# Second mixer of a two-block network: one weight low part behind each decay level on GpSimd, both decay mergings on VectorE

## The diff under test

The merging of `hg` (once per level, eight in all) leaves GpSimd and is done by VectorE directly ahead of the merging of `hf`. It waits until GpSimd has scaled the level's keys with the old `hg`, and GpSimd's key scaling waits for the merged `hg`. GpSimd's low parts of the projection tiles, which stood in groups of three, one, none, one, one, one, none, one behind the levels, stand one behind each level.

```diff
             def level(n):
                 b = ALL[n]
-                g, f, k = pairs_of(hg, b), pairs_of(hf, b), pairs_of(hk, b)
+                g, k = pairs_of(hg, b), pairs_of(hk, b)
                 if n:
...
+                    pool.wait_ge(g_merged, n)
                     pool.tensor_tensor(kk[:, :, 0, :], k[:, :, 0, :], g[:, :, 0, :], ALU.mult).then_inc(k_scaled, 1)
-                if n < len(ALL) - 1:
-                    if n:
-                        pool.wait_ge(f_merged, n)
-                    pool.tensor_tensor(g[:, :, 0, :], g[:, :, 0, :],
-                                       f[:, :, 1, b - 1:b].to_broadcast([P, HG * T // (2 * b), b]),
-                                       ALU.mult).then_inc(g_merged, 1)
-                    pool.wait_ge(g_merged, n + 1)
...
             lo(S_PAIRED + 1)
-            level(1)
-            for s in range(S_PAIRED + 2, S_PAIRED + 5):
-                lo(s)
-            level(2)
-            lo(S_PAIRED + 5)
-            level(3)
-            level(4)
-            lo(S_PAIRED + 6)
-            level(5)
-            lo(S_PAIRED + 7)
-            level(6)
-            lo(S_GH)
-            level(7)
-            level(8)
-            lo(S_GH + 1)
-            for s in range(S_GH + 2, S_OUT2 + 1):
+            for n in range(1, len(ALL)):
+                level(n)
+                lo(S_PAIRED + 1 + n)
+            for s in range(S_PAIRED + 1 + len(ALL), S_OUT2 + 1):
                 lo(s)
...
             def merge_decays(n):
 
                 b = ALL[n]
+                f, g = pairs_of(hf, b), pairs_of(hg, b)
+                if n:
+                    dve.wait_ge(k_scaled, n)
+                    dve.wait_ge(g_merged, n)
+                else:
+                    dve.wait_ge(f_ready, 2 * HG)
+                    dve.wait_ge(setup2, 1)
+                dve.tensor_tensor(g[:, :, 0, :], g[:, :, 0, :],
+                                  f[:, :, 1, b - 1:b].to_broadcast([P, HG * T // (2 * b), b]),
+                                  ALU.mult).then_inc(g_merged, 1)
                 dve.wait_ge(g_merged, n + 1)
-                f = pairs_of(hf, b)
                 dve.tensor_tensor(f[:, :, 1, :], f[:, :, 1, :],
```

## What the kernel has to compute

```
f = lower_bound + (1 - lower_bound) * sigmoid(f_logit)
kf = 1 - f
bc = cumsum(log(f))                      # along the tokens
scores[t, s] = sum_k q[t, k] * exp(bc[t, k] - bc[s, k]) * kf[s, k]    # s <= t
o_intra = scores @ v                     # plus the carried state of earlier chunks
```

## Baseline

| before | |
|---|---|
| median of 3 runs | 1349.33 us |
| profiled execution, own time | 1349.32 us |
| its span | 1347.3 us |
| TensorE matmul (PE) busy | 1332.8 us (99%) |
| VectorE (DVE) busy | 858.4 us (64%) |
| ScalarE (ACT) busy | 624.0 us (46%) |
| GpSimd (POOL) busy | 658.8 us (49%) |
| granted TensorE clock, mean | 0.997 |
| low parts L926 on POOL | 210, 488.8 us |

### Its profile

The page is one execution under the profiler, slowest core; times in us unless marked ns, Lnnn a source line. Parts: engine busy times, 40 slices in busy tenths (PEclk is TensorE's granted clock), DMA queues, the critical chain, the costliest instruction groups (busy, mean ns, idle before and its releaser), DMA issues.

```text
span 1347.3 us, 21993 instructions
## 1 busy us (share of the span) xinstructions
PE 1332.8 (99%) x8268; PEld 1136.6 (84%) x8268; DVE 858.4 (64%) x1682; ACT 624.0 (46%) x1097; POOL 658.8 (49%) x369
## 2 busy tenths in 40 slices
PE   8999999999999999999999998999999999999998
PEld 7878888888998888888889976788998889888887
DVE  5898876456778676767897978724579544531222
ACT  7236566464354445453223435674354554542222
POOL 7555232126264444444553489633364776654441
PEclk9999999999999999999999999999999999999999
DMA  7931121115535444445663232121242233253221
GB/s 217 227 102 41 55 63 49 32 33 172 172 99 167 142 150 153 146 136 156 207 207 108 93 94 64 33 63 39 88 157 94 84 104 108 81 194 103 86 87 63
DMA packets 188903, 150.59 MB, mean 112 GB/s; under 512 B 21625, under 2 KB 186723, under 8 KB 188304
## 3 DMA queue, kind: packets, MB, share of 16 engines
q1 hardware_dynamic: 187104, 148.78, 36.0%
q10 hardware_dynamic: 1200, 0.36, 0.1%
q0 software_dynamic: 512, 0.25, 0.1%
HBM read 145.18 MB, written 4.19 MB: 111 GB/s over the span
## 4 chain that ended last, share of the span: by engine, by line
PE 89%; POOL 5%; DVE 3%; issue 1%; ACT 1%; DMA 1%; SPq 0%; DVEq 0%; POOLq 0%; ACTq 0%
PE ps L2650 27%; PE ps L2651 26%; PE ps L2652 26%; POOL w_lo L926 3%; PE ps L2844 2%; PE ps L2900 1%; PE ps L2929 1%; POOL hg L746 1%; PE ps L3132 1%; DMA x_in<-in_x 1%; DVE qd L2303 0%; POOL kd_odd L742 0%; PE ps L3176 0%; PE ps L3161 0%; PE ps L3105 0%
## 5 line engine op out<-in xcount | busy, mean ns | idle before, releaser
L926 POOL TENSOR_TENSOR w_lo<-raw,w_hi 128x1024 fp32r<-128x1024 f32 (+2 forms) x210 | 488.8, 2332 | 572.9 <-ACT w_hi L1033 439.9
L2650 PE MATMUL ps<-h_hi,w_hi 128*128 128x512 f32 (+1 forms) x1308 | 479.4, 367 | 0.1
L2651 PE MATMUL ps<-h_lo,w_hi 128*128 128x512 f32 (+1 forms) x1308 | 474.9, 363 | 0.0
L2652 PE MATMUL ps<-h_hi,w_lo 128*128 128x512 f32 (+1 forms) x1308 | 474.2, 363 | 0.0
L2650 PEld LDWEIGHTS ps<-h_hi,w_hi 128*128 128x128 f32 x1308 | 247.8, 189 | 41.7 <-issue 4.7
L2652 PEld LDWEIGHTS ps<-h_hi,w_lo 128*128 128x128 f32 x1308 | 247.7, 189 | 38.9
L2651 PEld LDWEIGHTS ps<-h_lo,w_hi 128*128 128x128 f32 x1308 | 248.0, 190 | 35.8
L1033 ACT ACTIVATE w_hi<-raw 128x1024 fp32r<-128x1024 f32 (+2 forms) x166 | 164.7, 995 | 244.4 <-PE ps L2652 231.0
L2650 PE MATMUL ps<-g_hi,w_hi 128*128 128x512 f32 (+1 forms) x394 | 144.9, 368 | 0.0
L2652 PE MATMUL ps<-g_hi,w_lo 128*128 128x512 f32 (+1 forms) x394 | 144.4, 366 | 0.0
L2651 PE MATMUL ps<-g_lo,w_hi 128*128 128x512 f32 (+1 forms) x394 | 144.3, 366 | 0.0
(11 more groups left out here) (408 smaller groups left out, 1997.2 us busy)
## 6 DMA issues: line engine op xcount, KB each, us to landing
ada<-in_ada_w SPq DMA_DIRECT2D x48, 512.0 KB, 3.7
raw<-in_ffn_w_up SPq DMA_DIRECT2D x22, 1024.0 KB, 4.9
raw<-in_w_up SPq DMA_DIRECT2D x22, 1024.0 KB, 5.0
raw<-in_w_in SPq DMA_DIRECT2D x21, 1024.0 KB, 5.1
raw<-in_ffn_w_down SPq DMA_DIRECT2D x8, 896.0 KB, 5.8
raw<-in_w_down SPq DMA_DIRECT2D x8, 896.0 KB, 5.2
raw<-in_w_in SPq DMA_DIRECT2D x16, 256.0 KB, 3.7
raw<-in_w_out SPq DMA_DIRECT2D x4, 1024.0 KB, 5.0
```

Of the source, the lines that this page charges most:

```text
L926: pool.tensor_tensor(w_lo[slot % 4][:, 0:nk, :], part[:, :, slot % 2 * P:(slot % 2 + 1) * P], w_hi[slot % 4][:, 0:nk, :].bitcast(F32), ALU ...
L2650: pe.matmul(out_ap, w, x, start=first, stop=False, **kw)
L2651: pe.matmul(out_ap, w, xl, start=False, stop=False, **kw)
L2652: return pe.matmul(out_ap, wl, x, start=False, stop=last, **kw)
```

## Measured

Change in run time: +0.24%.

The changed kernel takes 1352.63 us (median of 13 runs) against 1349.33 us before. The ratio is 1.0024, 95% interval 1.0015 to 1.0033, that is 3.2 us slower (2.0 to 4.5 us).

The account below looks back on a forecast made before the run. The prediction took TensorE to be busy nearly throughout, so only its gaps in the second mixer could move the time: 1349.3 + 3 (first two levels) + 2 (middle levels) - 2 (late keys) = 1352.3 us, within 1346 to 1358 us.

Parts of the forecast that it names:

- The hold of a level: VectorE's time per level after the change: about 1.2 + 1.2 + 2.4 + 1.1 = 5.9 us, as one level took before.
- 3 us of waits: Net loss in the second mixer: 3 us at the first two levels, plus 2 in the middle, minus 2 at late keys.
- Nothing is won where VectorE had waited for GpSimd: Levels where VectorE had waited stay at 5.9 us; where it had not, 1 to 2 us are lost.
- The first levels lose 3 us: First two levels, where VectorE had not waited and step 0's reciprocals had hardly any slack: 3 us lost.
- About 2 us lost in the middle levels: Middle levels of the second mixer: about 2 us more lost, beyond the 3 us of the first two levels.
- 2 us won at the late keys: TensorE's 2.54 us wait before the level-3 chunk, for keys GpSimd made late: 2 us won back as keys come sooner.
- The way to the other side: VectorE ahead of GpSimd in all three products: level costs 3.6 us, both TensorE gaps close, about 1345 us; faster by over 0.2%: 0.2.
- the late reciprocals: VectorE's extra product per level, 1.22 us undisturbed, stands ahead of the reciprocals, behind which ScalarE and TensorE's transposes wait.

## Review

### Why the prediction was right

The forecast was 1352.3 us, slower; 1352.6 us was measured. The main cause is the one it named: VectorE was given one more 128x1024 product per level, and GpSimd's key scaling, released by that product, takes turns with VectorE's remaining ones. The hold of a level is the time from VectorE's first product, or its wait for GpSimd ahead of it, to the end of its query scaling; over the eight levels it grew from 38.8 to 45.2 us. With the whole change kept and only the key scaling moved behind VectorE's three products, the hold was 39.0 us, the kernel took 0.9982 of the time before in place of 1.0024, and TensorE's idle time between 800 and 880 us fell from 7.8 to 4.4 us (5.5 before). So the extra product as such (1.22 us) is bearable; the product with the turns is not.

That the time came within 0.4 us of the forecast is in part luck. Between the two profiled executions TensorE's idle time in the stretch grew by 2.2 us only, where the forecast adds up 3 us of waits; 0.7 us more is a shift ahead of the changed work, which differs from execution to execution. The mean granted clock over all runs was lower as well, 0.9961 after and 0.9972 before, about 1.5 us by estimate; the forecast has no term for it.

**The hold of a level.** The prediction added up 5.9 us from two undisturbed merges (1.2 us each), GpSimd's key scaling (2.4 us) and the rest of the query scaling (1.1 us); measured were 5.8 us at five of the seven later levels, 3.75 us at one and 6.2 us at the last. Of the two products that the key scaling falls into, at these five levels the query scaling alone is stretched (3.26 to 3.30 us against 1.22 us); the merging of `hf` goes ahead of the key scaling. That VectorE and GpSimd take turns is a rule of the Trainium skill, "SBUF — State Buffer", section "Who interferes with whom": a VectorE instruction with two inputs in SBUF contends with a GpSimd instruction that reads SBUF, for a port pair that one of them holds for a whole instruction. The trace agrees: the key scaling was issued at 824.96, the merge beside it ended at 826.08, and the query scaling ended at 829.37, 1.1 us after the end of the key scaling (828.29).

**Nothing is won where VectorE had waited for GpSimd.** Right in the sum. Taken over levels 1 to 7, VectorE is held 38.9 us after the change and 36.3 us before: seven more products cost 2.6 us. At the three levels where VectorE had waited for GpSimd, 16.9 us became 17.8 us. Of the other four, where the prediction counted 1 to 2 us lost at each, one lost 1.9 us and one 0.8 us, one stayed, and one won 0.9 us.

**The first levels lose 3 us.** The prediction counted them because VectorE had not waited for GpSimd there and the reciprocals behind its products had hardly any slack. The step was right in kind, and wrong in place and partly in size. The first level's hold grew from 2.5 us (802.11 to 804.59) to 6.25 us (802.79 to 809.04). Before:

```profile
802.11 1.21 DVE L2311 TENSOR_TENSOR hf<-hf 128x1024 f32<-128x1024 f32 x1
803.36 1.23 DVE L2303 TENSOR_TENSOR qd<-hq,hf 128x1024 f32<-128x1024 f32 x1
```

After:

```profile
802.79 1.22 DVE L2298 TENSOR_TENSOR hg<-hg,hf 128x1024 f32<-128x1024 f32 x1
804.04 1.23 DVE L2302 TENSOR_TENSOR hf<-hf 128x1024 f32<-128x1024 f32 x1
805.30 3.74 DVE L2285 TENSOR_TENSOR qd<-hq,hf 128x1024 f32<-128x1024 f32 x1
```

Before the change GpSimd had done its part of that level at 780.7 and 794.7 us. The turns it took there came out of time in which VectorE would have waited for TensorE: VectorE idled 1.11 us ahead of 799.66, and 3.66 us at the same place (ahead of 800.34) once GpSimd's part had moved. TensorE met the longer hold not at the transposes of step 0, as forecast, but earlier, at a projection tile that waits for a copy of values behind the query scaling (1.74 us). Copying the values earlier only moved the wait to the transposes (2.38 us) and left the time at 1.0023. With the first merge put back on GpSimd the ratio was 1.0010 instead of 1.0024, some 1.9 us, where 3 had been counted for the first two levels; the intervals overlap.

**About 2 us lost in the middle levels, 2 us won at the late keys.** Borne out by TensorE's waits in the two profiled executions: the transposes of step 6 wait 2.60 us, new, and those of step 3 2.05 instead of 1.78 us, while a wait of 0.59 us ahead of step 8 is gone, 2.3 us lost together; at the level-3 chunk and the transposes behind it 0.59 and 0.18 us remain of 2.54, 1.8 us won. With 1.74 us at the first level these make 2.2 us, which is the growth of TensorE's idle time; the sum of 3 us was somewhat high in its first term.

**The way to the other side**, 1345 us if VectorE goes ahead of GpSimd in all three products, did not come about by itself. With the key scaling moved behind the query scaling it did at every other level, and the kernel took 0.9982 of the time before, about 1346.9 us on the scale of the forecast.

**What the prediction left out** is the new order of the low parts. Alone on the kernel before it gives nothing (1.0001), though it removes the 2.54 us wait for the late keys, because the transposes behind VectorE then wait 2.24 us at one step, where it was 1.78 us, and 1.43 us at another, where there was no wait. Under the moved merging it matters: with the old order, three low parts in a row, and the key scaling behind them, take turns with all three products of one level (2.35, 3.30 and 3.25 us), and the kernel takes 1.0071. So the two halves do not add up. Either half alone takes away the wait for the late keys, which the prediction put down to the merging.

That the late reciprocals are the one path of the loss, as the prediction's wording has it, is too narrow: the first 1.74 us came by the copy of values. With the reciprocals formed ahead of the products the waits at the transposes went and the kernel became 1.0% slower, with VectorE standing idle for ScalarE (1.13 us in one level) in front of 5.8 us of products.

### What to carry to other kernels

Before work is moved between two engines that take turns at the same memory, count what it does to the turns: it is the release of the other engine's instruction, more than the 1.2 us product, that decides. Release the slower engine's work behind the faster engine's sequence and not within it, as long as its result is not needed first; here one changed wait turned 0.24% slower into 0.18% faster. And where an early instruction of the less busy engine lies in the other's idle time, it is better left there; the run with the first merge put back points that way (1.0010 against 1.0024), but its interval overlaps with that of the whole change.

### What had not been expected

In the two profiled executions the stretches at the lower clock lie elsewhere and cost the same: 3.5 us by estimate before and 3.4 us after (830 to 850 and 920 to 940 us before; 810 to 820 and 850 to 870 us after). In them TensorE runs at the lower of its two levels, 1.2 GHz: the 512-column matmuls then follow each other every 0.43 us instead of every 0.23 us. Before the change the clock fell after waits of 2.54 and 1.78 us that ended 8.4 us apart; after it, behind one wait of 1.74 us, and again behind one of 2.60 us. The stretch at 920 to 940 us of the kernel before follows no idle time of TensorE in the window ahead of it, and stays unexplained. The kernel with the later key scaling shows the same: a clock of 1.00 in every window from 800 to 920 us in spite of five waits of TensorE of 0.55 to 1.06 us, and 0.83 from 920 to 940 us. Where the waits grew much, as with the reciprocals first, the clock did add to the loss: 0.89 over 80 us.
